# A slot's products of high and low halves, issued by kind instead of by tile

**Trace summary.** How to read it: one execution, slowest core, us unless ns; L and a number is a source line. 1 busy time by engine, 2 the same in 40 slices (tenths; PEclk the granted TensorE clock), 3 DMA queues, 4 the chain that set the end, 5 groups by cost and what they waited for, 6 DMA issues and landing times.

```text
span 2901.4 us, 32132 instructions
## 1 busy us (share of the span) xinstructions
PE 2611.0 (90%) x11208; PEld 2071.5 (71%) x11208; DVE 1283.4 (44%) x1374; ACT 892.6 (31%) x1082; POOL 1043.6 (36%) x429
## 2 busy tenths in 40 slices
PE   7999989787768799998999997989898999799997
PEld 6888757555546588876788885777776777588875
DVE  3332452555654533324433244675754334533324
ACT  3222134334652322212322214444432331322212
POOL 5444431101223444444444443322222324444442
PEclk9999989888888899999999998999999999999998
DMA  4233211001112232222223321111111222132321
GB/s 136 94 101 99 96 45 37 29 22 34 57 47 66 65 102 94 97 100 79 73 97 98 101 101 58 61 55 58 51 59 59 72 65 80 65 101 94 102 91 68
DMA packets 61205, 218.20 MB, mean 75 GB/s; under 512 B 10556, under 2 KB 10556, under 8 KB 61024
## 3 DMA queue, kind: packets, MB, share of 16 engines
q1 hardware_dynamic: 60720, 216.03, 22.7%
q0 software_dynamic: 432, 1.45, 0.1%
HBM read 215.36 MB, written 2.10 MB: 75 GB/s over the span
## 4 chain that ended last, share of the span: by engine, by line
PE 63%; issue 20%; DVE 9%; POOL 4%; ACT 3%; DMA 0%; POOLq 0%; ACTq 0%; DVEq 0%; SPq 0%
PE ps L420 20%; PE ps L422 19%; PE ps L421 19%; POOL sb_wl L357 3%; DVE sb_x L1209 2%; DVE sb_x L1193 1%; PE ps L500 1%; DVE sb_rec L1328 1%; POOL sb_xl L376 0%; DVE sb_lq L1357 0%; ACT sb_th L959 0%; DMA sb_x<-x_in 0%; DVE sb_lx L1253 0%; DVE sb_lq L1356 0%; PE ps L565 0%
## 5 line engine op out<-in xcount | busy, mean ns | idle before, releaser
L357 POOL TENSOR_TENSOR sb_wl<-sb_raw,sb_wh 128x1024 fp32r<-128x1024 f32 (+1 forms) x376 | 975.1, 2594 | 1735.0 <-ACT sb_wh L785 1735.0
L420 PE MATMUL ps<-sb_xh,sb_wl 128*128 128x512 f32 x2240 | 917.7, 410 | 146.2 <-DVE sb_xl L1224 75.9
L421 PE MATMUL ps<-sb_xl,sb_wh 128*128 128x512 f32 x2240 | 893.3, 399 | 0.0
L422 PE MATMUL ps<-sb_xh,sb_wh 128*128 128x512 f32 x2240 | 892.2, 398 | 0.0
L785 ACT ACTIVATE sb_wh<-sb_raw 128x1024 fp32r<-128x1024 f32 (+1 forms) x376 | 418.9, 1114 | 1372.6 <-PE ps L422 1364.1
L420 PEld LDWEIGHTS ps<-sb_xh,sb_wl 128*128 128x128 f32 x2240 | 433.7, 194 | 272.9 <-issue 145.9
L421 PEld LDWEIGHTS ps<-sb_xl,sb_wh 128*128 128x128 f32 x2240 | 434.6, 194 | 93.0 <-issue 6.1
L422 PEld LDWEIGHTS ps<-sb_xh,sb_wh 128*128 128x128 f32 x2240 | 433.3, 193 | 94.2
L1151 DVE SCALAR_TENSOR_TENSOR sb_hf<-sb_sg,ps 128x512 f32<-128x512 f32 x88 | 60.5, 688 | 598.2 <-PE ps L422 598.2
L420 PE MATMUL ps<-sb_hh,sb_wl 128*128 128x512 f32 x704 | 280.0, 398 | 0.0
L422 PE MATMUL ps<-sb_hh,sb_wh 128*128 128x512 f32 x704 | 278.4, 396 | 0.0
(11 more groups left out here) (280 smaller groups left out, 2391.1 us busy)
## 6 DMA issues: line engine op xcount, KB each, us to landing
sb_raw<-w_in SPq DMA_DIRECT2D x176, 512.0 KB, 3.3
sb_raw<-w_out SPq DMA_DIRECT2D x64, 704.0 KB, 4.0
sb_raw<-w_od SPq DMA_DIRECT2D x72, 512.0 KB, 3.3
sb_raw<-w_ev SPq DMA_DIRECT2D x32, 512.0 KB, 3.4
sb_raw<-w_evo SPq DMA_DIRECT2D x16, 512.0 KB, 3.3
sb_raw<-w_odo SPq DMA_DIRECT2D x16, 512.0 KB, 3.3
sb_x<-x_in SPq DMA_DIRECT2D x1, 2048.0 KB, 13.4
out<-sb_x SPq DMA_DIRECT2D x1, 2048.0 KB, 7.2
```

Of the source, the lines that this page charges most:

```text
L357: pool.tensor_tensor(wl[:, sl.par, 0:n], raw[:, sl.par, 0:n], wh[:, sl.par, 0:n].bitcast(F32), ALU.subtract).then_inc(lo_done, 1)
L420: pe.matmul(out, w_l, rh(k), start=start and k == 0, stop=False)
L421: pe.matmul(out, w_h, rl(k), start=False, stop=False)
L422: mm = pe.matmul(out, w_h, rh(k), start=False, stop=stop and k == kt - 1)
```

**Old kernel.**

| what | before |
|---|---|
| time, median of 3 runs (lowest to highest) | 2908.34 us (2905.99 to 2914.55) |
| span of the profiled execution | 2901.4 us |
| mean granted TensorE clock | 0.949 |
| PE busy, DVE, ACT, POOL | 2611.0 us (90%), 1283.4 (44%), 892.6 (31%), 1043.6 (36%) |
| chain that ended last: PE, issue, DVE, POOL, ACT | 63%, 20%, 9%, 4%, 3% |
| one low half of weights on GpSimd (L357, 376 of them) | 2594 ns mean |
| TensorE idle before L420 until a low half of x by VectorE (L1224) | 75.9 us in 11 waits |

**Task.**

```python
def layer_norm(x, g, b):
    xf = x.astype(jnp.float32)
    mu = jnp.mean(xf, axis=-1, keepdims=True)
    var = jnp.mean(jnp.square(xf - mu), axis=-1, keepdims=True)
    return ((xf - mu) * lax.rsqrt(var + LN_EPS) * g + b).astype(x.dtype)

def swiglu_ffn(x, w_in, w_out):
    gate, up = jnp.split(x @ w_in, 2, axis=-1)
    return (jax.nn.silu(gate) * up) @ w_out
...
    def trunk(x):
        cos, sin = rope_tables(x.shape[1])
        for l in range(DEPTH):
            x = layer_norm(ALPHA * x + 0.5 * swiglu_ffn(x, ffn_a_w_in[l], ffn_a_w_out[l]), ln_g[l, 0], ln_b[l, 0])
            if l % 2 == 0:
                e = l // 2
                mix = even_mixer(x, ev_w_in[e], ev_w_out[e], ...
            else:
                o = l // 2
                mix = odd_mixer(x, od_w_in[o], od_w_out[o], ...
            x = layer_norm(ALPHA * x + mix, ln_g[l, 1], ln_b[l, 1])
            x = layer_norm(ALPHA * x + 0.5 * swiglu_ffn(x, ffn_b_w_in[l], ffn_b_w_out[l]), ln_g[l, 2], ln_b[l, 2])
        return x
```

**Modification.**

`proj` issues the 24 (or 33) products of a slot by kind. First come all products high x high, after a wait for the high half of the weights alone; then, in an ordinary slot, all of high weights x low x, then, after the wait for the low half of the weights, all of low weights x high x. In the fresh slot (`late`) the low weights come second and the low x last; there the first kind waits for each tile's `xh`, and the last for each tile's `xl`. The number of products, their operands and what is summed stay the same.

```diff
--- before.py
+++ after.py
@@ -410,31 +410,47 @@
             for s in (lg_mm, rvt_mm, a_pv, a_diag_mm):
                 pe.sem_inc(s, 1)
 
-            def proj(bank, kt, sl, rh, rl, start=True, stop=True):
+            def proj(bank, kt, sl, rh, rl, start=True, stop=True, late=False):
+
+                out = ps[:, bank, :]
+
+                def w(half, k):
+                    return half[:, sl.par, k * P:k * P + P]
+
+                def low_weights(last):
+                    pe.wait_ge(lo_done, sl.n + 3)
+                    for k in range(kt):
+                        mm = pe.matmul(out, w(wl, k), rh(k), start=False, stop=last and k == kt - 1)
+                    return mm
 
                 pe.wait_ge(hi_done, sl.n + 3)
-                pe.wait_ge(lo_done, sl.n + 3)
-                out = ps[:, bank, :]
                 for k in range(kt):
-                    w_h, w_l = (w[:, sl.par, k * P:k * P + P] for w in (wh, wl))
-                    pe.matmul(out, w_l, rh(k), start=start and k == 0, stop=False)
-                    pe.matmul(out, w_h, rl(k), start=False, stop=False)
-                    mm = pe.matmul(out, w_h, rh(k), start=False, stop=stop and k == kt - 1)
+                    pe.matmul(out, w(wh, k), rh(k), start=start and k == 0, stop=False)
+                if late:
+                    low_weights(False)
+                for k in range(kt):
+                    mm = pe.matmul(out, w(wh, k), rl(k), start=False, stop=stop and late and k == kt - 1)
+                if not late:
+                    mm = low_weights(stop)
                 mm.then_inc(w_used, 1)
 
             def of_x(bank, sl, fresh=None):
 
+                first = [fresh is not None]
+
                 def x_l(k):
-                    return xl[:, k, :]
-
-                def x_h(k):
                     if fresh is not None:
-
                         s, n = (xl_dve, LOW_DVE) if k in LOW_DVE else (xl_pool, tuple(set(range(KD)) - set(LOW_DVE)))
                         pe.wait_ge(s, len(n) * fresh + sum(m <= k for m in n))
+                    return xl[:, k, :]
+
+                def x_h(k):
+                    if first[0]:
+                        pe.wait_ge(xh_done, KD * fresh + k + 1)
+                        first[0] = k < KD - 1
                     return xh[:, k, :]
 
-                proj(bank, KD, sl, x_h, x_l)
+                proj(bank, KD, sl, x_h, x_l, late=fresh is not None)
 
             def ffn_in(fi, n0, st):
                 with pe.Fori(0, FT // 2) as i:
```

**Forecast.** TensorE, 90% busy, was taken to bound most of the kernel. +17 us at five stage starts, about -2 in the first stage and -2.5 in the even mixer summed to about +12.5: 2920 us, range 2905 to 2931.

**Effect.** Change in run time: +0.41%.

| what | after |
|---|---|
| time, median of 5 runs (lowest to highest) | 2920.95 us (2918.18 to 2927.27) |
| ratio to the kernel before (2908.34 us, median of 5), 95% interval | 1.0041, 1.0022 to 1.0059 |
| profiled execution: its own time, its span | 2918.18 us, 2916.6 us |
| mean granted TensorE clock | 0.946 |
| PE, DVE, ACT, POOL busy | 2616.1 us, 1283.5, 892.2, 1043.8 |

The kernel became 0.4% slower. Busy times hardly moved; the two spans differ by 15.2 us, which is a little more than the medians do (12.6 us).

The account below looks back on a forecast made before the run.

Parts of the forecast that it names:

- The loss at a start: Fresh slots after a layer norm: 17 products left behind the last high half, about 3.5 us later at five starts, +17 us.
- The ordinary slots cost nothing: Inside the feed-forward stages: products follow without gaps, both weight halves ready, so reordering them should be worth nothing.
- The first stage: Stage whose x comes from memory: it loses its wait for low weights, about -2 us.
- The recurrence of the even mixer: Even mixer: eight waits for low weights could each shrink by 2.4 to 2.6 us; only one counted, -2.5 us.
- strongest counter: Even mixer: if all eight waits stand in the loop's path, they give 20 us instead of 2.5, ending at 2904 us.
- ScalarE's and VectorE's chain: Even mixer's loop: the recurrence on these two engines, not the projection, sets the period, so most shortened waits give nothing.

**Why the prediction was right.**

**The main cause.** The kernel became 0.41% slower (0.22 to 0.59%) because the new order of the fresh slot leaves more work behind the last tile of x. Before, each tile's three products ran as soon as its halves were there, and three were left when the last low half came. Now only the high x high products fill the waits, and 17 products, the last tile's own among them, are left when the last high half comes. From that moment to the work that waits for the slot, the five stage starts took 32.3 us together instead of 12.7. With the fresh slots alone put back into the old order they took 12.6 us and the kernel 2906.7 us, beside 2909.79 for the kernel before (ratio 0.9985, 0.9970 to 1.0001); with the fresh slots alone grouped, 32.4 us and 2925.23 us (1.0053, 1.0035 to 1.0071).

**The loss at a start.** The prediction counted the 17 products at half and at full clock and took 3.5 us for each of five starts, 17 us. In the second stage, the one it was worked out for, it put the end of the 17 at 6.1 us behind the last high half; the next slot started 6.05 us behind it, where it had been 2.58, a difference of 3.47. Two starts cost more (4.5 and 4.7 us), because there the clock rose later: by their distances about 12 and 13 of the 16 products ran at half clock instead of eight. The five came to 19.6 us, 15% more than the term, and the difference is the clock's and not the count's.

**The clock is about half of it.** While TensorE waited for x in the second stage and did seven products in 13.8 us, the granted clock was 0.50, that is 1.2 GHz, and the first eight products with low weights ran 0.43 us apart; at the full 2.4 GHz they run 0.23 us apart. With 24 additional products per start that keep the engine busy during the wait, the clock was 1.00 for the same 17 products in the second stage, and the five starts cost 10.2 us more than before instead of 19.6 (in the last of them the first six still ran at half clock). The Trainium skill ("TensorE: Matmul & The Clock Gate", section "Wait — 56ns, not 53.3ns?") gives 426.7 ns from start to start for 512 columns at 1.2 GHz and 215.7 ns at 2.4 GHz. The trace agrees at the half clock (eight in 3.41 us, 426 ns each); at the full clock it shows 226 to 231 ns here (eight in 1.81 to 1.85 us), and the measurement decides. With ten products left instead of 17, the starts cost 10.1 us more than before, at half clock in four of the five. So both factors are shown: how many products are left, and at which clock they run.

**The ordinary slots cost nothing.** The prediction held that inside the feed-forward stages the new order is worth nothing. Between the first SiLU of a stage and its end the two traces drift by at most 0.04 us in about 360 us, although every slot now waits in its middle. Even the fresh order is free there: it runs in the first slot of all eleven passes of the loop, with its waits long met.

**The first stage.** About 2 us were expected back, since the second slot no longer waits for low weights. The trace gained 2.5 us there, of which 0.3 come from x having landed earlier in that execution. With the fresh slots alone grouped and the ordinary ones in the old order, the stage lost 1.4 us instead, x's landing aside.

**The recurrence of the even mixer.** The prediction counted one of the eight waits for low weights, 2.5 us, and named as its strongest counter that all eight give 20 us. One counts: between the first and the second time that ScalarE reads the recurrence's projection out of its bank (`sb_lum`, an eviction) the trace gains 3.75 us, and the other runs with grouped ordinary slots 3.0 to 4.0; with the ordinary slots in the old order the gain was 0.0. Then the gain stops growing: over the six passes that follow it shrinks by 0.35 us. TensorE does start earlier in the pass and finishes earlier, as the two timelines of one pass show, before:

```profile
757.78 0.58 ACT L946 ACTIVATE sb_lum<-ps 128x512 f32<-128x512 f32 x1
...
760.44 0.76 PE L420 MATMUL ps<-sb_xh,sb_wl 128*128 128x512 f32 x1 [6.07 <-POOL sb_wl L357]
...
767.39 3.60 PE L613 MATMUL ps<-sb_lx,sb_lbd 128*128 128x512 f32 x8
```

and after:

```profile
756.73 0.57 ACT L962 ACTIVATE sb_lum<-ps 128x512 f32<-128x512 f32 x1
...
756.88 3.78 PE L428 MATMUL ps<-sb_xh,sb_wh 128*128 128x512 f32 x8 [7.30 <-ACT sb_wh L801]
...
756.90 2.37 POOL L357 TENSOR_TENSOR sb_wl<-sb_raw,sb_wh 128x1024 fp32r<-128x1024 f32 x1 [15.86 <-ACT sb_wh L801]
...
760.46 2.12 PE L432 MATMUL ps<-sb_xl,sb_wh 128*128 128x512 f32 x8
...
762.41 1.99 PE L423 MATMUL ps<-sb_xh,sb_wl 128*128 128x512 f32 x8
...
764.30 1.98 PE L629 MATMUL ps<-sb_lx,sb_lbd 128*128 128x512 f32 x4
```

The first products start with the high weights, while GpSimd is still making the low ones, and the block-diagonal products (L629) start at 764.30 where they started at 767.39, 3.1 us earlier. But the eviction at 756.73 came at 757.78 before, and the next ones come 0.8 to 1.0 us earlier: the passes take 23.1 to 24.5 us as before, although TensorE's work lies some 2 us earlier in them. So TensorE's end does not set the period. That ScalarE's and VectorE's chain does, as the prediction held, fits this but was not tested by itself.

**The sum.** Predicted +12.5 us, measured +12.6 by the medians. That agreement is partly luck. In the two traces the starts lost 19.6, the first stage gained 2.5, the even mixer gained 1.0 net (3.75 gained at the recurrence, 2.8 lost in the mLSTM's heads, in one of which the traces show the clock rising later inside the projection) and the odd one gained 0.4. That makes 15.7 us, where the spans differ by 15.2; most of the other half microsecond is gained around the layer norms that end the third and the sixth stage. The loss in the mLSTM was not in the prediction. It need not be the change's: with the same order of the ordinary slots, the heads lost 2.7 us again when the fresh slots alone were put back, lost nothing with ten products left, and gained 3.2 us with the additional products in the waits; and two profiles of the unchanged kernel differ by 3.0 us in the projections ahead of them. This was not settled.

**What to carry to other kernels.**

When operands arrive tile by tile, what an order costs is the work that can only be done after the last one has come, so each tile's products belong right behind its arrival, even if that means waiting for its slower half. Grouping by kind can pay where one operand of a whole group is late and the engine's result is waited for; here that was one of the recurrence's eight waits, and a faster end of an engine that the loop does not wait for gave nothing. Look at the granted clock too: here TensorE did seven products in 13.8 us while it waited, met the remaining work at half clock, and a product left for the end cost 0.43 us instead of 0.23, almost twice as much, until the clock rose.

**What the runs showed of the hardware.**

- Additional products that nobody reads made a start shorter: with 24 of them in the second stage's wait the 17 products that remained ran at a clock of 1.00, and the slot's result was taken 4.25 us after the last high half instead of 6.25.
- The granted clock of a mixer differs between executions, and its time with it: HGRN2's part took 7.7 us more at 0.93 and 3.7 us less at 0.98 than at 0.96. The mLSTM's projections were 3.0 us longer in a second profile of the same kernel (0.94 instead of 0.96 from 414 to 505 us). By these numbers such a part can hide or feign a gain of 0.1 to 0.3%.
